# Hybrid decoder trunk on eight cores: low parts of the weights halved between GpSimd and VectorE, and a new order of slots

### What is the reference?

```python
h = rmsnorm(x, norm_g)
a_val, a_gate, a_z, q, k, v, b_z, c_b, c_c, c_x, c_z, gates = split(h @ w_in)
u = causal_depthwise_conv(a_val * sigmoid(a_gate), conv_a_w) + conv_a_b     # 31 taps
y_a = (silu(layernorm(u, ln_a_g, ln_a_b)) * silu(a_z)) @ w_a_out
o = rmsnorm(diff_attention(q, k, v, lam), subln_g) * (1 - lam_init)         # 4 heads, causal
y_b = (o * silu(b_z)) @ w_b_out
y_c = (c_b * causal_depthwise_conv(c_c * c_x, conv_c_w) * silu(c_z)) @ w_c_out   # 3 taps
g = sigmoid(gates + gate_b)                                                 # 3 x 1024
x = x + (g[0] * y_a + g[1] * y_b + g[2] * y_c) @ w_o
out = rmsnorm(x, final_g)                                                   # 2048 x 1024, float32
```

### Which lines change?

The low part of most weight tiles behind `PART1` is made in two halves of 512 columns, the first by GpSimd and the second by VectorE, each with its own semaphore; 14 tiles stay whole on GpSimd and 7 go whole to VectorE. TensorE waits for each half ahead of the matmuls that read it. The slots of the groups `cc`, `cx`, `cb`, `cz` are interleaved with those of the gates `ga` and `gb`. The lags of the attention pieces, the slots of the layer norm's steps and of the query selections are others, and the layer norm's product is cut in two. The last two output tiles are run together, first for one block of 128 rows, then for the other. In the diff functions of the same pattern are cut.

```diff
 OWN = (...
-       + [("ga", m) for m in range(2, M_OUT)]
-       + [(kind, h) for h in range(H) for kind in ("cc", "cx", "cb", "cz")]
-       + [("gb", m) for m in range(M_OUT)])
+       + [("ga", m) for m in range(2, 5)]
+       + [("cc", 0), ("cx", 0), ("ga", 5), ("cb", 0), ("ga", 6), ("cz", 0)]
+       + [("cc", 1), ("cx", 1), ("ga", 7), ("cb", 1), ("gb", 0), ("cz", 1)]
+       + [("cc", 2), ("cx", 2), ("gb", 1), ("cb", 2), ("gb", 2), ("cz", 2)]
+       + [("cc", 3), ("cx", 3), ("gb", 3), ("cb", 3), ("gb", 4), ("cz", 3)]
+       + [("gb", m) for m in range(5, M_OUT)])
...
-POOL_TO = YB_AT - AHEAD
-POOL_PARTS = 4
-def lo_on_pool(w):
+VECTOR_LOS = (12, 74, 75, 76, 77, 78, 79)
+POOL_LOS = (28, 29, 34, 35, 37, 41, 44, 45, 47, 54, 56, 61, 72, 73)
+def lo_on_pool(w, half):
     s = w - KV_TILES
     if s < 0:
         return s % 2 == 0
-    if s < FIRST + AHEAD or s >= POOL_TO:
-        return s < POOL_TO or s % 2 == 0
-    if s - 3 >= MIX_AT:
-        return s % 2 != 1
-    return OWN[s - 3][0] not in ("ga", "gb")
+    if s < FIRST or s in POOL_LOS:
+        return s not in VECTOR_LOS
+    return half == 0 and s not in VECTOR_LOS
...
-SCALE_LAGS = ((1, 3, 5, 6, 7),) * (H - 2) + ((1, 3, 4, 5, 6), (1, 1, 1, 2, 3))
-COMB_LAGS = ((2, 4, 6, 7, 8),) * (H - 2) + ((2, 4, 5, 6, 7), (2, 2, 2, 3, 4))
-TURN_LAGS = ((4, 6, 8, 9, 10),) * (H - 2) + ((4, 6, 7, 8, 9), (3, 4, 5, 6, 7))
-PV_LAGS = ((6, 8, 10, 11, 12),) * (H - 2) + ((6, 8, 9, 10, 11), (4, 5, 6, 7, 8))
-O_LAGS = tuple(lags[-1] for lags in PV_LAGS)
-SELECT_AT = [FIRST + 3] + [UNIT_SLOT[HEAD_UNITS * h + 3] for h in range(H - 1)]
+SCALE_LAGS = ((2, 4, 6, 8, 10), (2, 4, 6, 7, 8), (2, 4, 5, 6, 7), (1, 1, 2, 3, 4))
+COMB_LAGS = ((3, 5, 7, 9, 11), (3, 5, 7, 8, 9), (3, 5, 6, 7, 8), (2, 2, 3, 4, 5))
+TURN_LAGS = ((4, 6, 8, 10, 12), (4, 6, 8, 9, 10), (4, 6, 7, 8, 9), (3, 4, 5, 6, 7))
+PV_LAGS = ((6, 8, 10, 12, 14), (6, 8, 10, 11, 12), (6, 8, 9, 10, 11), (4, 5, 6, 7, 8))
+ADD_LAGS = ((6, 9, 11, 13, 15), (6, 9, 11, 12, 13), (6, 8, 9, 10, 11), (4, 5, 6, 7, 8))
+O_LAGS = tuple(lags[-1] for lags in ADD_LAGS)
+SELECT_AT = [FIRST + 3] + [UNIT_SLOT[HEAD_UNITS * h + 3] + 3 for h in range(H - 1)]
+SELECTED_AT = SELECT_AT[:1] + [s + 1 for s in SELECT_AT[1:]]
...
-LN_VAR_AT = LN_SUM_AT + 5
+LN_SQSUM_AT = LN_SUM_AT + 5
+LN_VAR_AT = LN_SUM_AT + 7
 LN_SPREAD_AT = LN_SUM_AT + 9
-LN_TANH_AT = LN_SUM_AT + 12
-LN_PROD_AT = LN_SUM_AT + 15
+LN_TANH_AT = LN_SUM_AT + 11
+LN_PROD_AT = LN_SUM_AT + 14
+LN_PROD2_AT = LN_SUM_AT + 17
...
-            def weight_ready(w):
-                pe.wait_ge(w_lo[w % 2], w // 2 + 1)
+            def weight_ready(w, half):
+                pe.wait_ge(w_lo[w % 2][half], w // 2 + 1)
...
             def project(r, s, n):
                 for k in range(KT):
+                    if k == KT // 2:
+                        weight_ready(KV_TILES + s, 1)
...
-                else:
-                    weight_ready(KV_TILES + s)
-                    final_tile(s - FIN_AT)
+                elif s < SLOTS - 2:
+                    weight_ready(KV_TILES + s, 0)
+                    weight_ready(KV_TILES + s, 1)
+                    final_tile(s - FIN_AT, range(NT))
+                elif s == SLOTS - 2:
+                    for t in range(NT):
+                        for i in (KT - 2, KT - 1):
+                            if t == 0:
+                                weight_ready(KV_TILES + FIN_AT + i, 0)
+                                weight_ready(KV_TILES + FIN_AT + i, 1)
+                            final_tile(i, (t,))
...
             def split_lo(w):                                  # VectorE; GpSimd alike, in 256 columns
                 dve.wait_ge(w_hi, w + 1)
-                if lo_handed_over(w):
-                    dve.wait_ge(w_lo[w % 2], w // 2)
-                dve.tensor_tensor(split_slot(w)[:, 1, :], raw(w), split_slot(w)[:, 0, :].bitcast(F32),
-                                  ALU.subtract).then_inc(w_lo[w % 2], 1)
+                for half in range(2):
+                    if lo_on_pool(w, half):
+                        continue
+                    if lo_handed_over(w, half):
+                        dve.wait_ge(w_lo[w % 2][half], w // 2)
+                    cols_ = slice(half * CHUNK, (half + 1) * CHUNK)
+                    dve.tensor_tensor(split_slot(w)[:, 1, cols_], raw(w)[:, cols_], split_slot(w)[:, 0, cols_].bitcast(F32),
+                                      ALU.subtract).then_inc(w_lo[w % 2][half], 1)
```

More of the change, by code:

```diff
@@ L146, in lo_on_pool, with lo_handed_over @@
         return s % 2 == 0
-    if s < FIRST + AHEAD or s >= POOL_TO:
-        return s < POOL_TO or s % 2 == 0
-    if s - 3 >= MIX_AT:
-        return s % 2 != 1
-    return OWN[s - 3][0] not in ("ga", "gb")
-def lo_handed_over(w):
-    return w >= 2 and lo_on_pool(w) != lo_on_pool(w - 2)
+    if s < FIRST or s in POOL_LOS:
+        return s not in VECTOR_LOS
+    return half == 0 and s not in VECTOR_LOS
+def lo_handed_over(w, half):
+    return w >= 2 and lo_on_pool(w, half) != lo_on_pool(w - 2, half)
 def weight_place(s):
@@ L424, in build @@
         const_pool, const_step, lam_dot, lam_exp = sem("const_pool"), sem("const_step"), sem("lam_dot"), sem("lam_exp")
-        w_hi, w_lo = sem("w_hi"), [sem("w_lo0"), sem("w_lo1")]
+        w_hi, w_lo = sem("w_hi"), [[sem(f"w_lo{b}_{half}") for half in range(2)] for b in range(2)]
         xsq_done, xvar_ready, xpow_done, x_scale_ready = (
@@ L451, in build @@
             sem("ln_pow"), sem("ln_n"), sem("ln_tanh"), sem("zaf_ready"), sem("za_hi"), sem("za_lo"))
+        ln_widened = sem("ln_widened")
         acc_ready, merged_ready, mt_hi, mt_lo = sem("acc_ready"), sem("merged_ready"), sem("mt_hi"), sem("mt_lo")
@@ L567, in load_raw @@
                 before = w - RAW if w >= KV_TILES + RAW else w - KV_TILES
-                sp.wait_ge(w_lo[before % 2], before // 2 + 1)
+                for half in range(2):
+                    sp.wait_ge(w_lo[before % 2][half], before // 2 + 1)
                 sp.dma_start(raw(w), w_stream[w, :, :]).then_inc(w_loaded[w % RAW], 16)
@@ L697, in key_group @@
                 if f == 0:
-                    weight_ready(h)
+                    weight_ready(h, 0)
+                    weight_ready(h, 1)
                 for k in range(KT):
@@ L713, in value_group @@
                     if f == 0 and t == 0 and k % 2 == 0:
-                        weight_ready(w)
+                        weight_ready(w, 0)
+                        weight_ready(w, 1)
                     for q in range(3):
@@ L795, in times_v @@
                 if i in (1, 2, 4):
-                    wait(pe, ob_free, PARTS_O * h + {1: 0, 2: 1, 4: 3}[i])
+                    wait(pe, ob_free, PARTS_O * h + {1: 0, 2: 1, 4: 2}[i])
                 if i < HEAD_UNITS - 1:
@@ L846, in ln_spread_group, with final_tile @@
                 mm.then_inc(ln_summed, 1)
-            def final_tile(i):
+            def final_tile(i, tiles):
                 W = split_slot(KV_TILES + FIN_AT + i)
@@ L852, in final_tile @@
                 pe.wait_ge(mt_lo, i + 1)
-                for t in range(NT):
+                for t in tiles:
                     rows = slice(t * P, (t + 1) * P)
@@ L864, in final_tile @@
                             mm.then_inc(fin_done, 1)
-                if i < KT - 1:
+                if i < KT - 2:
                     mm.then_inc(fin_tile, 1)
@@ L909, in _ @@
                     for i in range(2):
+                        weight_ready(KV_TILES + s, i)
                         y_group(GROUP["yb", 2 * (s - YB_AT) + i], s, ZB, i * KB * P)
-                else:
-                    weight_ready(KV_TILES + s)
-                    final_tile(s - FIN_AT)
+                elif s < SLOTS - 2:
+                    weight_ready(KV_TILES + s, 0)
+                    weight_ready(KV_TILES + s, 1)
+                    final_tile(s - FIN_AT, range(NT))
[6 more added lines that the diff above has]
+                            final_tile(i, (t,))
                 if s == LN_MEAN_AT - 1:
@@ L1141, in _ @@
                     zb_hi_head(h)
-                for h, i in of_head_at(s, PV_LAGS):
+                for h, i in of_head_at(s, ADD_LAGS):
                     if i > 0:
@@ L1180, in split_lo @@
                 pool.wait_ge(w_hi, w + 1)
-                if lo_handed_over(w):
[L1183 to L1188, removed]
+                for half in range(2):
+                    if not lo_on_pool(w, half):
+                        continue
+                    if lo_handed_over(w, half):
+                        pool.wait_ge(w_lo[w % 2][half], w // 2)
+                    for i in range(2 * half, 2 * half + 2):
+                        cols_ = slice(i * D // 4, (i + 1) * D // 4)
+                        a = pool.tensor_tensor(split_slot(w)[:, 1, cols_], raw(w)[:, cols_],
+                                               split_slot(w)[:, 0, cols_].bitcast(F32), ALU.subtract)
+                    a.then_inc(w_lo[w % 2][half], 1)
             def x_power(i):
@@ L1222, in _ @@
```

(22 more changed lines are left out.)

### What did one profiled run look like?

The page is one execution under the profiler, slowest core; times in us unless marked ns, Lnnn a source line. Parts: engine busy times, 40 slices in busy tenths (PEclk is TensorE's granted clock), DMA queues, the critical chain, the costliest instruction groups (busy, mean ns, idle before and its releaser), DMA issues.

```text
span 515.6 us, 9043 instructions; the slowest of 8 cores (508.1 to 515.6 us)
## 1 busy us (share of the span) xinstructions
PE 471.7 (91%) x3338; PEld 443.3 (86%) x3338; DVE 333.8 (65%) x740; ACT 241.6 (47%) x468; POOL 195.1 (38%) x267
## 2 busy tenths in 40 slices
PE   0699999999999999999978699999979998999994
PEld 0688899998989899998977699899979998999973
DVE  0846447667676777643444578878878788755945
ACT  3644223333222423313746587748647756444442
POOL 3450403214040323024834403969850122546550
PEclk9999999999999999999989999999999999999997
DMA  8999885775949477434899666766855554444722
GB/s 227 336 256 262 238 202 170 154 235 138 248 95 228 131 181 229 123 83 123 195 277 299 168 208 203 283 187 204 289 189 197 185 183 142 146 163 163 283 86 81
DMA packets 43302, 100.40 MB, mean 195 GB/s; under 512 B 4031, under 2 KB 20799, under 8 KB 43259
## 3 DMA queue, kind: packets, MB, share of 16 engines
q1 hardware_dynamic: 43259, 99.83, 65.4%
HBM read 81.99 MB, written 17.83 MB: 194 GB/s over the span
## 4 chain that ended last, share of the span: by engine, by line
PE 63%; DVE 13%; DMA 8%; ACT 7%; POOL 4%; issue 4%; SPq 1%; DVEq 0%; ACTq 0%; POOLq 0%
PE PJ L727 17%; PE PJ L703 17%; PE PJ L716 16%; DMA Wraw<-w_stream 6%; PE PJ L745 5%; POOL Wp L1186 2%; DMA PB<-x_t 2%; PE SC L861 2%; ACT PB L1047 2%; POOL WKV L1186 1%; DVE negm L1447 1%; DVE Wp L1269 1%; ACT WKV L935 1%; PE TB L782 1%; ACT Wp L935 1%
## 5 line engine op out<-in xcount | busy, mean ns | idle before, releaser
L1186 POOL TENSOR_TENSOR Wp<-Wraw,Wp 128x256 fp32r<-128x256 f32 x148 | 111.9, 788 | 133.5 <-ACT Wp L935 133.4
L727 PE MATMUL PJ<-hT,Wp 128*128 128x256 f32 (+2 forms) x1032 | 137.3, 291 | 1.9 <-POOL Wp L1186 1.2
L727 PEld LDWEIGHTS PJ<-hT,Wp 128*128 128x128 f32 x1032 | 133.1, 191 | 3.5 <-POOL Wp L1186 1.4
L703 PE MATMUL PJ<-hT,WKV 128*128 128x256 f32 x768 | 94.3, 284 | 6.4 <-DVE hT L1330 4.7
L703 PEld LDWEIGHTS PJ<-hT,WKV 128*128 128x128 f32 x768 | 93.1, 191 | 7.6 <-issue 5.5
L716 PE MATMUL PJ<-WKV,hT 128*128 128x512 f32 x384 | 91.2, 396 | 0.0
L716 PEld LDWEIGHTS PJ<-WKV,hT 128*128 128x128 f32 x384 | 71.6, 188 | 16.1
L935 ACT ACTIVATE Wp<-Wraw 128x1024 fp32r<-128x1024 f32 x57 | 60.3, 1057 | 19.9 <-PE PJ L745 9.3
L1186 POOL TENSOR_TENSOR WKV<-Wraw,WKV 128x256 fp32r<-128x256 f32 x64 | 49.2, 800 | 35.6 <-ACT WKV L935 35.6
L727 PE MATMUL PJ<-hT,WKV 128*128 128x256 f32 (+1 forms) x408 | 54.4, 291 | 2.0 <-POOL WKV L1186 2.0
L727 PEld LDWEIGHTS PJ<-hT,WKV 128*128 128x128 f32 x408 | 51.7, 194 | 2.4 <-POOL WKV L1186 2.4
(11 more groups left out here) (190 smaller groups left out, 624.1 us busy)
## 6 DMA issues: line engine op xcount, KB each, us to landing
Wraw<-w_stream SPq DMA_DIRECT2D x84, 512.0 KB, 5.1
PB<-x_rows SPq DMA_DIRECT2D x18, 512.0 KB, 8.9
PB<-x_t SPq DMA_DIRECT2D x16, 512.0 KB, 11.1
keys<-GT SPq DMA_DIRECT2D x64, 128.0 KB, 3.3
values<-PB SPq DMA_DIRECT2D x16, 512.0 KB, 4.9
WKV<-keys SPq DMA_DIRECT2D x16, 512.0 KB, 7.5
WKV<-values SPq DMA_DIRECT2D x16, 512.0 KB, 6.7
out<-PB SPq DMA_DIRECT2D x4, 256.0 KB, 2.1
```

The source lines that it names most:

```text
L703: mm = pe.matmul(pj(r)[:, 0:HALF], WKV[:, h, 1 if q == 2 else 0, k * P:(k + 1) * P], token_blocks(hT[:, 1 if q == 1 else 0, k, :], f), sta ...
L727: mm = pe.matmul(pj(r)[:, 0:NT * n], W[:, 1 if q == 2 else 0, k * P:(k + 1) * P], own_tokens(hT[:, 1 if q == 1 else 0, k, :], n), start=(k ...
L1186: a = pool.tensor_tensor(split_slot(w)[:, 1, cols_], raw(w)[:, cols_], split_slot(w)[:, 0, cols_].bitcast(F32), ALU.subtract)
```

### How long did it take before?

| what | value |
|---|---|
| time, median of 3 runs (lowest, highest) | 517.36 us (516.77, 518.41) |
| the profiled execution's own time, its span on the slowest core | 517.66 us, 515.6 us |
| TensorE matmul busy | 471.7 us, 91% |
| VectorE, ScalarE, GpSimd busy | 333.8, 241.6, 195.1 us |
| TensorE busy in 300 to 320, 320 to 350, 350 to 380 us | 19.94 of 20, 28.80 of 30, 26.52 of 30 us |
| TensorE busy in 380 to 410, 410 to 440, 440 to 470 us | 30.00, 27.57, 30.00 of 30 us |
| VectorE busy in 320 to 350, 350 to 380, 380 to 410, 410 to 440 us | 25.86, 24.70, 23.89, 24.25 of 30 us |
| chain that ended last | TensorE 63%, VectorE 13%, DMA 8%, ScalarE 7%, GpSimd 4% |

### Faster or slower?

Change in run time: +5.5%.

The changed kernel took 546.25 us (median of 4 runs, 545.58 to 546.58); the kernel before took 517.36 us beside it (median of 3 runs). The ratio is 1.0554, with a 95% interval of 1.0529 to 1.0578: slower, by about 29 us.

What follows compares the result with a forecast made beforehand. TensorE was taken to bound the kernel from about 250 us on, so only its holes and the tail could be won: 1, 2.5, 1.5 and about 1 us, together 6, less 2 for new waits, giving 513.4 us, range 508.5 to 518.5.

Steps and rivals of the forecast that it cites:

- The new lags give the first heads one to two more slots: Attention behind the key and value part: later lags give slack, counted with 2.5 us off the transposes' 6.1 us of waits.
- 2.5 us off the 6.1 us of the transposes' waits: TensorE's transposes, waiting for VectorE's low halves (4.0 us) and combining (2.1 us), were to wait 2.5 us less.
- Halves on VectorE instead of bursts: Weight tiles' low parts: load barely changes, halves take about 0.65 us on VectorE, its 1.28 us bursts shrink.
- 2 us for new waits: Given back from the 6 us gain, because VectorE now waits for ScalarE's high part in most slots.
- The rival that was named: 47 half tiles behind ScalarE delay VectorE's maxima and low halves; TensorE's waits grow 3 us, to 520.5 us; slower: chance 0.17.
- 1 us of weight waits: TensorE's waits for low parts of weight tiles, behind the key and value part, were to shrink by 1 us.
- 1.5 us of score waits: TensorE's scores waiting for ScalarE's exponentials, before and after 290 us, were to lose 1.5 us.
- 1 us of the tail: Kernel's end: first 128 rows finish some 2.5 us sooner, so ScalarE's squares leave the tail, about 1 us.

### Why was the prediction wrong?

**The main cause.** The new tables put the combining of the probabilities one slot ahead of the transposes that read it, for 16 of the 20 units of attention, where before it was two slots ahead or more for all but one. With only the scaling and the combining put back by one slot the changed kernel took 521.5 us in place of 546.3; with only the same shift of these two tables put into the kernel before, that one went from 519.7 to 536.1 us, with 19.4 us of such waits. TensorE's transposes waited 26.2 us for the combining in the changed kernel, 2.1 us before.

**"The new lags give the first heads one to two more slots."** This is the step that failed. Compared with its old self, a table does give more time: transposes and products with the values are later, though only for the last two pieces of the first head. What counts is the distance between the table of the producer and that of the consumer in the same kernel. Scaling and combining were moved later by one slot for the second and third head while the transposes stayed, and by up to three for the first head while its transposes moved by two at most, so the distance fell from two slots to one. The forecast took 2.5 us off the 6.1 us of the transposes' waits; 4.0 us of them, for the turned low halves, did vanish, and 24 us for the combining came.

**Halves on VectorE instead of bursts.** The forecast had the halves of the low parts as nearly neutral, with 2 us for new waits. With the distance put right, the kernel took 521.5 us with halves and 513.2 us with each tile on one engine, so they cost about 8 us, and about 12 us beside the missing slot. A half took 0.80 to 0.85 us in the mean, where 0.65 was reckoned. ScalarE's high part releases VectorE and GpSimd for the same tile, and where GpSimd has begun on its half, VectorE's takes up to 1.29 us instead of 0.69. The Trainium skill, "SBUF — State Buffer", section "Who interferes with whom", says that a VectorE instruction with two SBUF inputs contends with a GpSimd instruction that reads SBUF; the subtraction is such an instruction on both engines, and the trace agrees: 0.68 us for the half that ran nearly alone, 1.22 us for the one beside GpSimd. With the distance right, VectorE's pieces of 512 columns of the `Wp` buffers took 0.81 us in the mean with halves and 0.71 us with each tile on one engine. How the 8 us divide over this and other waits was not isolated: in the two kernels with the distance right, 519.9 and 511.6 us long in the profile, TensorE's busy time is the same (474.8 and 474.3 us) and the difference is idle time in several waits, none of them 3 us longer.

**The rival that was named** had the half tiles, each behind ScalarE in VectorE's list, delay TensorE by 3 us. It had the right engine; the halves cost 8 to 12 us, and it did not see the missing slot.

**1 us of weight waits.** The forecast took 1 us off TensorE's waits for low parts of weight tiles. Too small a term to matter: from 290 us on they are 1.5 us before and 1.5 us after.

**1.5 us of score waits.** The forecast took this off the scores' waits for ScalarE's exponentials, 4.6 us before in the whole span (2.5 us of them from 290 us on). They were 0.8 us in the changed kernel, whose TensorE stood waiting elsewhere, but 5.2 us in the kernel with the distance right and each tile on one engine: no gain of the new tables' own is shown.

**1 us of the tail.** The forecast let ScalarE's squares of the first 128 rows leave the end of the kernel. Nothing came of it. The matmuls at 502.56 us that it took for the last were the last but one tile's, and in the kernel before these squares ended at 508.13 us, ahead of the addition of the last bank (508.73 us). From the start of the last three matmuls to the end it is 8.4 us before and 8.5 us after.

**The clock was left out.** A stall was priced at its own length. But with the stalls TensorE's granted clock, in the mean of 30 us, fell from 1.00 to between 0.89 and 0.94 from 320 to 470 us, and the same matmuls took 11.2 us more, beside 17.5 us of added idle time. With the combining one slot earlier it was 1.00 again up to 410 us.

**The other parts are a gain.** With the slot put back and each tile on one engine, the rest of the change (new slots, lags of heads, layer norm steps, the order of the last tiles) brought the kernel to 513.2 us, 1.4% under the kernel before (interval 0.8 to 2.0%). That the forecast's 513.4 us is near this is luck: it was made for the kernel with the new tables and the halves. The transposes' waits (6.1 to 3.2 us) and the weight waits (1.5 to 0.4 us from 290 us on) did fall there about as forecast, but the score waits and the tail gave nothing, and the kernel before took 520.7 us beside it, so that the gain was some 7 us where 4 were forecast.

### What carries over to other kernels?

In a kernel whose engines each work down a list in slots, check for each producer and consumer the distance in slots, in the new tables, against the length of the chain between them; a table that moves later is slack for its inputs and a loss for its readers. An engine that is 65 to 80% busy can still be the one that is waited for, if its list has a piece that waits ahead of the piece that is wanted. And a tile that two engines share is not made in half the time when both start on the same event and get in each other's way, as the halves' 0.80 to 0.85 us in place of 0.65 show.

### What did the runs show of the hardware?

TensorE's granted clock fell behind some of the stalls in an otherwise busy stretch. After a wait of 3.18 us the timeline and the stretches of the changed kernel read:

```profile
319.44 1.11 PE L795 MATMUL TB<-identf,PB 128*128 128x128 f32 x4 [3.18 <-DVE PB L1535]
...
320.78 0.63 PE L782 MATMUL SC<-WKV,QF 128*128 128x512 f32 x1
...
332.06 0.40 PE L782 MATMUL SC<-WKV,hT 128*128 128x512 f32 x1
...
319.00:320.00 1.00, 0.56 (x3) 0.56 (x4) 1.00 (x2) 0.00 (x0) 0.00 (x0) 0.50 0.00 0
320.00:326.00 6.00, 6.00 (x28) 5.61 (x27) 3.09 (x4) 3.60 (x7) 1.42 (x2) 0.55 0.62 198
326.00:332.00 6.00, 5.64 (x44) 5.33 (x44) 2.68 (x4) 3.54 (x6) 2.99 (x3) 1.00 0.45 156
```

Four transposes take 1.11 us here and 0.66 us behind shorter waits, and a matmul of 512 columns 0.63 us here and 0.40 us later. The granted clock is 0.50 (1.2 GHz) just behind the wait and 1.00 (2.4 GHz) from 326 us on. The Trainium skill, "TensorE: Matmul & The Clock Gate", section "What's actually happening", has two levels of the clock, 1.2 and 2.4 GHz, set by how busy TensorE has been. The granted clock of 0.91 from 320 to 350 us agrees, as a mean over stretches at either level.

Between 300 and 470 us it fell to 0.50 six times, behind waits of 3.18, 2.93, 1.82, 2.76, 2.60 and 3.15 us. Behind waits of 1.26 to 1.73 us it stayed at 1.00, and so it did in the kernel before behind its longest wait of this stretch, 2.76 us at 378 us, while in the kernel of 513.2 us it fell behind one of 1.58 us. The length of a wait alone does not decide.

VectorE's subtraction of 512 columns goes from a shortest of 0.68 us, with a median of 0.69, to a longest of 1.29 in the changed kernel. What the order of VectorE and GpSimd does is seen in two neighbouring tiles:

```profile
295.58 0.69 DVE L1299 TENSOR_TENSOR Wp<-Wraw,Wp 128x512 fp32r<-128x512 f32 x1 [3.92 <-ACT Wp L958]
298.64 1.23 DVE L1299 TENSOR_TENSOR Wp<-Wraw,Wp 128x512 fp32r<-128x512 f32 x1
...
295.63 1.92 POOL L1212 TENSOR_TENSOR Wp<-Wraw,Wp 128x256 fp32r<-128x256 f32 x2 [2.69 <-ACT Wp L958]
297.88 1.44 POOL L1212 TENSOR_TENSOR Wp<-Wraw,Wp 128x256 fp32r<-128x256 f32 x2 [0.34 <-ACT Wp L958]
```

Where VectorE began 0.05 us ahead, its half took 0.69 us and GpSimd's two pieces 1.92 us. Where GpSimd had begun 0.76 us ahead, VectorE's half took 1.23 us and GpSimd's pieces 1.44 us. At least 13 of VectorE's halves in that kernel began 0.04 to 0.05 us ahead, and each of them took 0.69 us.

A whole tile of 1024 columns took 1.22 us in the median in the kernel before, so a cut in two costs 2 x 0.69 - 1.22 = 0.16 us even without GpSimd beside it.
